# Decoder layer with expert retrieval: 19 gathered-row dot products placed earlier in VectorE's order

## The chip, the cores and the metric

One core of a Trainium2 chip. The core has five engines with a queue each that is executed in order: TensorE (PE in the profile), VectorE (DVE), ScalarE (ACT), GpSimd (POOL) and SyncE (SP), and 16 DMA engines that serve the transfers which SP, ACT and POOL issue. Engines wait for one another through semaphores. The metric is the device time in microseconds of one execution.

## The reference

A sequence of 1024 tokens (16 meta tokens are put ahead of it and dropped later), width 1024. A mixer (pooling and short convolution) is followed by a retrieval of experts:

```
q = xn @ w_query                          # 8 heads, two halves of 128
s = q . sub_keys                          # 128 scores for each half
s1, i1 = top_k(s half 0, 16); s2, i2 = top_k(s half 1, 16)
top_s, pos = top_k(s1[:, None] + s2[None, :], 16)
idx = i1 * 128 + i2 at pos;  gates = softmax(top_s)
u = expert_u[idx];  v = expert_v[idx]     # 128 experts a token, out of 16384
h = h + sum over k of gates * gelu(u . xn) * v
out = rmsnorm(h)
```

## The kernel before

The 1024 tokens are eight tiles of 128. The mixer runs in four groups of two tiles (`GRPS`, n = 0 to 3). For each group PE computes projections, output projection, queries and scores (`steps`); DVE does the elementwise part and, in the gaps, the ranking (top-16 and index arithmetic) of the two tiles of the group before. A plan written by a small program sets where: `FILL` names eight places in a group with a time each, `take` hands every place units of ranking until their costs (`COST`) reach that time, and `fill(n, where)` emits them. The last place of a group is "query", with 66 us.

The experts are then applied in two ways. For four of the eight tiles (the gathered ones) POOL fetches, for each of the 128 choices k, one row per token with an indirect DMA: a 128 x 1024 tile into a ring of eight slots (line 533). DVE multiplies and reduces it against xf (u table, line 969) or adds it into an accumulator (v table, line 980). These are the units "row", 1024 in all: `ROWS` has eight passes of 128; rows 0 to 255 are the u passes of the first two gathered tiles. `gathered_row` waits for the row's DMA (`row_in`), POOL waits for a free slot (`rows_used`).

The other four tiles (the dense ones) go over all 16384 experts: PE computes u . x for tiles of 128 experts (line 656, 128 tiles), ACT applies gelu (line 805), DVE multiplies with a table of gates (line 1030, "gate"), PE multiplies with v (line 668), DVE adds the result ("sum", line 1036). The tables of gates are in HBM. For two dense tiles POOL adds the gates into a zeroed table by 256 indirect scatter DMAs (line 508), which stand on POOL's queue ahead of every gather. For the other two the tables are built after the mixer: DVE normalises the routes (lines 984 to 988), PE transposes them (line 631), ACT copies them (line 773), and then 32 batches (`BATCHES`) of one-hot matrices follow. DVE makes the second one-hot of each batch (line 1168, eight instructions) and for even batches the first (line 1164); ACT makes the first of odd batches (lines 781 and 783); PE multiplies them (line 642), ACT copies the product (line 795), SP writes the table (line 457). Up to four batches are in flight (`HOTBUFS`).

SP then loads eight v tiles, waits until all table writes and all scatters have landed, and loads the gates and, behind them, the u tiles from the fifth on (lines 459 to 475). The first four u tiles are loaded earlier.

After the tables DVE follows `order`, a single list: the ranking of tiles 6 and 7 mixed with rows 0 to 255, then the other rows, and between them the 256 items "gate" and "sum", spread by the accumulated cost of the units.

Of the kernel before, what the change touches and what calls it, by code (L numbers as in the profile page):

```python
# [18 lines left out]
GRPS = SEQ // GW  # L19
# [5 lines left out]
HK = HEADS * TOPK  # L25
# [26 lines left out]
BATCHES = TABLED * P // HOTS  # L52
# [13 lines left out]


FILL = (("conv0", 4.0), ("conv1", 4.0), ("conv2", 4.0), ("conv3", 4.0), ("gate", 4.0), ("y", 6.0), ("outp", 20.0), ("query", 66.0))
DENSE_SPEED = 1.03


def program(nc, hT, x_rows, w_all, sub_keys, pool_w, small, rows_g, expert_u, expert_v, uT, out):
# [43 lines left out]
    for g in range(GROUPS):  # L116
        dense += [("piece", g, n) for n in range(SUMS)]
        first = VJ * (g + 1) + 2
# [4 lines left out]
    first_row = {s: HK * i for i, s in enumerate(ROWS)}  # L123
# [3 lines left out]
    with ctx:  # L127
        def sb(name, shape, dt=FP32):
            return ctx.enter_context(nc.sbuf_tensor(name, shape, dt))
# [34 lines left out]
        hots = at(12288, HOTBUFS * 2 * HOTS, KEYS).rearrange("p (c s t) j -> p c s t j", c=HOTBUFS, s=2)  # L164
# [30 lines left out]
        place = sb("place", [P, SCATTERED, HK], U32)  # L195
# [96 lines left out]

        COST = {"keys": 6.8, "cands": 1.4, "pairs": 6.2, "digits": 3.4, "pick": 3.9, "keep": 2.0, "spread": 1.5, "row": 1.35}

        def ranking_of(r):
# [1 line left out]
                    + [("digits", r, 0)] + [("pick", r, q) for q in range(4)] + [("keep", r, 0)])  # L299

        plan, to_rank = {}, []

        def take(us):
            got, spent = [], 0.0
            while spent < us and to_rank:
                unit = to_rank.pop(0)
                if unit[0] == "next place":
                    break
                got.append(unit)
                spent += COST[unit[0]]  # L310
                if unit[0] == "keep":
                    kept_at[unit[1]] = spent
            return got
# [5 lines left out]
        for n in range(GRPS):  # L319
            if n > 0:  # L320
                one, two = ranking_of(GT * (n - 1)), ranking_of(GT * (n - 1) + 1)
                if GT * (n - 1) in SCATTER_RANK:
                    a, b = SCATTER_RANK[GT * (n - 1)], SCATTER_RANK[GT * (n - 1) + 1]
                    two = two[:2] + [("spread", a, 0)] + two[2:] + [("next place", 0, 0), ("spread", b, 0)]
                to_rank += one + two
            for where, us in FILL:
                plan[n, where] = take(us)
                for kind, r, _ in plan[n, where]:
                    if kind == "keep" and r in SCATTER_RANK:
                        if where == "query":  # L330
                            late_by = int((kept_at[r] + 2.0) / QUERY_US)
                            after = ("query", n, late_by) if late_by < 4 else ("score", n, min(3, 2 * (late_by - 4) + 1))
                        else:
                            after = {"conv0": ("bcv", n, 1), "conv1": ("bcv", n, 2), "conv2": ("bcv", n, 3), "conv3": ("bcv", n, 4),
                                     "gate": ("bcv", n, 5), "y": ("bcv", n, 5), "outp": ("ynorm", n, 0)}[where]
                        exp_after[after].append(SCATTER_RANK[r])
        assert not to_rank

        first = [("row", r, 0) for r in range(2 * HK)]
        rank_last = ranking_of(6) + ranking_of(7)  # L340
        late = []
        for i, unit in enumerate(rank_last):
# [3 lines left out]
        for i, (table, t) in enumerate(ROWS[2:], 2):  # L346
# [8 lines left out]
            if table == "v":  # L355
                late.append(("total", t, 0))
                tail = t
        price = {"weight": 0.4, "gates": 3.0, "finish": 1.6, "total": 1.4, **COST}
        cost = np.cumsum([price[u[0]] for u in late])
        items = [("gate", a, 0) if kind == "tile" else ("sum", a, n) for kind, a, n in dense]  # L360
        order, done = [], 0
        for unit, c in zip(late, cost):
            order.append(unit)
            until = min(len(items), int(len(items) * c / cost[-1] * DENSE_SPEED))
            order += items[done:until]
# [6 lines left out]


        beside = {x: [] for x in range(KEYS)}
        x, early = 0, []
        for kind, a, b in order:
            if kind == "gate":
                x = a
# [5 lines left out]
            elif kind == "keep" and a == TILES - 1:  # L384

                beside[x] += [("exp", 0)] + [("dots", t) for t in early]
                early = None
# [444 lines left out]
        def _(dve):  # L832
# [208 lines left out]
                    nc.vector.scalar_tensor_tensor(out=sums[:, a, :], in0=sums[:, a, :], scalar=col[:, 5 + a:6 + a], in1=g_final[:],  # L1041
                                                   op0=ALU.mult, op1=ALU.mult).then_inc(d_out, 1)

            def fill(n, where):
                for u in plan[n, where]:
                    unit(*u)

            def norm_x(n):
# [108 lines left out]
            for b in range(BATCHES):  # L1157
                c = b % HOTBUFS
                if b % (P // HOTS) == 0:
                    dve.wait_ge(turned_out, b // (P // HOTS) + 1)  # L1160
                if b >= HOTBUFS:
                    dve.wait_ge(table_full, 2 * (b - HOTBUFS) + 2)
                if b % 2 == 0:
                    nc.vector.tensor_tensor(hots[:, c, 0], iota[:].unsqueeze(1).to_broadcast([P, HOTS, KEYS]),
                                            routeT[:, 0, b * HOTS:(b + 1) * HOTS].unsqueeze(2).to_broadcast([P, HOTS, KEYS]), ALU.is_equal)
                for t in range(HOTS):
                    k = b * HOTS + t
                    last = nc.vector.tensor_scalar(hots[:, c, 1, t, :], iota[:], routeT[:, 1, k:k + 1], routeT[:, 2, k:k + 1], ALU.is_equal, ALU.mult)  # L1168
                last.then_inc(hot_gated, 1)

            for u in order:
                unit(*u)
# [39 lines left out]
```

## Time and profile before

| | |
|---|---|
| median of 3 executions | 2730.79 us |
| lowest, highest | 2729.88, 2738.78 us |
| profiled execution, its span | 2729.88, 2728.1 us |
| PE busy | 2497.9 us (92%) |
| DVE busy | 1994.9 us (73%) |
| ACT busy | 300.8 us (11%) |
| POOL busy | 1654.8 us (61%) |
| DMA | 857.94 MB, mean 314 GB/s |

The span runs from the first to the last instruction. Busy shares are averages: the mixer takes the first 700 us, the tables and the end of the scatter the next 175, the dense and gathered work the rest. In an order-of-time view a row gives the start, the length, engine, line and operation of one instruction or of several merged ones (xcount); in brackets stands how long the engine was idle before it and what released it.

### The profile page before, as it was taken

To read this page: it belongs to the slowest core of one execution; us is meant where nothing else is said; L and a number is where in the kernel's file an instruction comes from. 1 tells how busy PE (TensorE), PEld (TensorE's weight loads), DVE (VectorE), ACT (ScalarE), POOL (GpSimd) and SP (SyncE) were. 2 spreads that over 40 slices of the span, in tenths; PEclk is the share of its full clock that TensorE was granted. 3 is DMA by queue.
4 is the path that set the end of the run, shared out by engine and by line. 5 is a ranking of instruction groups with operands and counts; after the bars stand their busy time and mean duration, and the time that the engine had idled before them with its cause. 6 is when DMAs were issued, how large, how long until landed. Compare 5 with 4: busy or idle time off the path is not lost.

```text
span 2728.1 us, 23888 instructions
## 1 busy us (share of the span) xinstructions
PE 2497.9 (92%) x7654; PEld 1403.9 (51%) x7654; DVE 1994.9 (73%) x4114; ACT 300.8 (11%) x527; POOL 1654.8 (61%) x1296
## 2 busy tenths in 40 slices
PE   7999999989772999999999999989899898999982
PEld 6888888878650444444444444434344343444431
DVE  2307877778661978877878797777878777797889
ACT  1112121111770000000000000000000000000000
POOL 0000377777776667656676576766657677675665
PEclk9999999999995999999999999999999999999996
DMA  6844556555695998978999999999999999999998
GB/s 262 330 167 159 170 141 163 151 123 137 142 228 188 354 350 298 403 286 330 380 335 419 376 411 412 372 403 396 412 403 378 413 355 400 397 411 406 397 377 345
DMA packets 287886, 857.94 MB, mean 314 GB/s; under 512 B 60305, under 2 KB 99217, under 8 KB 273169
## 3 DMA queue, kind: packets, MB, share of 16 engines
q0 software_dynamic: 185472, 541.28, 54.8%
q1 hardware_dynamic: 92016, 281.58, 27.4%
q10 hardware_dynamic: 10272, 33.56, 3.1%
q8 instruction: 61, 1.00, 0.1%
q14 instruction: 65, 0.52, 0.1%
HBM read 807.94 MB, written 48.37 MB: 314 GB/s over the span
## 4 chain that ended last, share of the span: by engine, by line
PE 30%; POOL 30%; DMA 20%; issue 14%; DVE 5%; ACT 1%; another core or an unknown queue 1%; DVEq 0%; ACTq 0%; SPq 0%; POOLq 0%
POOL ring L533 15%; POOL gate_tables L508 14%; DMA ring<-in_expert_v,idx 11%; PE pairs L656 10%; PE pairs L668 10%; PE pairs L550 6%; DMA ring<-in_expert_u,idx 6%; DVE arena L980 2%; DMA gate_tables<-gate,place 2%; PE pairs L593 2%; DVE xf L980 1%; DMA arena<-in_uT 1%; PE pairs L560 1%; PE pairs L581 0%
## 5 line engine op out<-in xcount | busy, mean ns | idle before, releaser
L656 PE MATMUL pairs<-arena 128*128 128x512 f32 x2048 | 887.1, 594 | 59.1 <-DMA arena<-in_uT 54.3
L668 PE MATMUL pairs<-arena 128*128 128x512 f32 x2048 | 897.1, 599 | 43.6 <-DVE arena L1030 43.6
L533 POOL DMA_INDIRECT ring<-in_expert_u,idx x512 | 673.5, 1315 | 333.2 <-DVE dots L969 212.6
L533 POOL DMA_INDIRECT ring<-in_expert_v,idx x512 | 565.2, 1104 | 284.6 <-issue 131.2
L969 DVE CUSTOM_DVE_ANT_0 junk<-ring,xf 128x1024 bf16<-128x1024 f32 x512 | 608.7, 1221 | 130.7 <-DMA ring<-in_expert_u,idx 127.2
L508 POOL DMA_INDIRECT gate_tables<-gate,place x256 | 409.7, 1601 | 440.8 <-DVE gate L988 310.6
L656 PEld LDWEIGHTS pairs<-arena 128*128 128x128 f32 x2048 | 390.3, 191 | 552.9 <-issue 496.7
L668 PEld LDWEIGHTS pairs<-arena 128*128 128x128 f32 x2048 | 392.5, 192 | 545.5 <-issue 545.5
L980 DVE SCALAR_TENSOR_TENSOR arena<-ring,arena 128x1024 f32<-128x1024 f32 x381 | 474.2, 1283 | 108.0 <-DMA ring<-in_expert_v,idx 105.8
L550 PE MATMUL pairs<-arena 128*128 128x272 f32 (+1 forms) x2048 | 464.2, 389 | 14.1 <-DVE arena L1054 7.4
L550 PEld LDWEIGHTS pairs<-arena 128*128 128x128 f32 x2048 | 391.8, 192 | 82.8 <-DVE arena L1054 7.8
L805 ACT ACTIVATE arena<-pairs 128x512 f32<-128x512 f32 x128 | 76.2, 597 | 1440.3 <-PE pairs L656 1161.9
L1030 DVE TENSOR_TENSOR arena<-arena 128x512 f32<-128x512 f32 x128 | 88.1, 689 | 112.5 <-DMA arena<-gate_tables 66.3
L980 DVE SCALAR_TENSOR_TENSOR xf<-ring,arena,xf 128x1024 f32<-128x1024 f32 x126 | 155.0, 1289 | 8.6 <-DMA ring<-in_expert_v,idx 7.9
L1036 DVE TENSOR_TENSOR arena<-arena,pairs 128x512 f32<-128x512 f32 x128 | 87.2, 681 | 68.5 <-PE pairs L668 49.8
L593 PE MATMUL pairs<-arena 128*128 128x256 f32 x512 | 113.5, 384 | 8.3 <-DVE arena L1098 8.3
L593 PEld LDWEIGHTS pairs<-arena 128*128 128x128 f32 x512 | 98.4, 193 | 23.4 <-issue 6.7
L642 PE MATMUL pairs<-arena 128*128 128x128 f32 x512 | 63.2, 283 | 27.5 <-ACT arena L795 20.7
L847 DVE MAX8 tops<-arena 128x8 f32<-128x128 f32 x128 | 27.9, 280 | 72.7 <-ACT arena L757 61.2
L642 PEld LDWEIGHTS pairs<-arena 128*128 128x128 f32 x512 | 60.4, 197 | 30.5 <-issue 24.7
L1168 DVE TENSOR_SCALAR arena<-iota,arena 128x128 f32<-128x128 f32 x256 | 68.4, 367 | 0.0
L969 DVE DVE_READ_ACCUMULATOR2_ANT dots<- 128x1 f32 x512 | 41.9, 82 | 0.0
(141 smaller groups left out, 959.2 us busy)
## 6 DMA issues: line engine op xcount, KB each, us to landing
arena<-in_w_all SPq DMA_DIRECT2D x80, 1024.0 KB
arena<-in_uT SPq DMA_DIRECT2D x128, 512.0 KB
arena<-in_expert_v SPq DMA_DIRECT2D x128, 512.0 KB
arena<-gate_tables SPq DMA_DIRECT2D x32, 1024.0 KB
gate_tables<-junk ACTq DMA_DIRECT2D x4, 4096.0 KB, 30.5
gate_tables<-arena SPq DMA_DIRECT2D x8, 2048.0 KB
ring<-in_expert_u,idx POOLq DMA_INDIRECT x512
ring<-in_expert_v,idx POOLq DMA_INDIRECT x512
```

The source lines that it names most:

```text
L508: nc.gpsimd.indirect_dma_start(out=g_flat, out_offset=bass.IndirectOffsetOnAxis(ap=place[:, t, k:k + 1], axis=0), in_=gate[:, t, k:k + 1], ...
L533: nc.gpsimd.indirect_dma_start(out=ring[:, r % RING, :], out_offset=None, in_=expert_u if table == "u" else expert_v, in_offset=bass.Indir ...
L550: last = nc.tensor.matmul(out_, w[:, k, c * P:(c + 1) * P], xn[:, k, :], start=(k == 0), stop=(k == KD - 1))
L593: last = nc.tensor.matmul(both[t][:, q * SUB:(q + 1) * SUB], yT[:, k, t * P:(t + 1) * P], w[:, k, :], start=(k == 0), stop=(k == KD - 1))
L642: last = nc.tensor.matmul(g_bank[(2 * b + m) % 4][:, q * KEYS:(q + 1) * KEYS], hots[:, c, 0, 4 * m + q, :], hots[:, c, 1, 4 * m + q, :], s ...
L656: last = nc.tensor.matmul(s_bank[x % 4], uslot[:, x % USLOTS, k * P:(k + 1) * P], xfT[:, k, :], start=(k == 0), stop=(k == KD - 1))
L668: last = nc.tensor.matmul(o_bank[n % 4], gated[:, x % GSLOTS, t * P:(t + 1) * P], vrows[:, j, half * 512:(half + 1) * 512], start=(j == 0) ...
L805: nc.scalar.activation(gated[:, x % GSLOTS, :], s_bank[x % 4], ACT.Gelu).then_inc(act_ready, 1)
L969: nc.vector.tensor_tensor_reduce(out=junk[:, r % 2, :], in0=row, in1=xf[:, t % 2, :], scale=1.0, scalar=0.0, op0=ALU.mult, op1=ALU.add, ac ...
L980: nc.vector.scalar_tensor_tensor(out=to[:, k % 2, :], in0=row, scalar=weight[:, k:k + 1], in1=h2 if k == 0 else to[:, k % 2, :], op0=ALU.m ...
L1030: nc.vector.tensor_tensor(s, s, gtab[a // GJ % 2][:, :, a % GJ, :], ALU.mult).then_inc(w_ready, 1)
L1036: nc.vector.tensor_tensor(piece, piece, o_bank[b % 4], ALU.add).then_inc(o_added, 1)
```

## The change

The planner may now also hand out row units. `take` gets a flag; with it, a place whose time is not yet used up when no ranking is left takes rows 0, 1, 2 and so on. The flag is set in the last group (n = 3) and for a new place after every odd hot batch ("hots", `HOT_FILL`, 1.0 us). The rows that were handed out are taken off the list `first` that feeds `order`. `early` is adjusted so that ACT's gelu over the dot products of a u pass is still placed if a whole pass was handed out.

```diff
+HOT_FILL = 1.0
...
-        def take(us):
+        rows = 0
+
+        def take(us, with_rows):
+            nonlocal rows
             got, spent = [], 0.0
-            while spent < us and to_rank:
-                unit = to_rank.pop(0)
-                if unit[0] == "next place":
+            while spent < us:
+                if to_rank:
+                    unit = to_rank.pop(0)
+                    if unit[0] == "next place":
+                        break
+                elif with_rows and rows < 2 * HK:
+                    unit = ("row", rows, 0)
+                    rows += 1
+                else:
                     break
...
-                plan[n, where] = take(us)
+                plan[n, where] = take(us, n == GRPS - 1)
...
-        first = [("row", r, 0) for r in range(2 * HK)]
+        for b in range(BATCHES):
+            plan["hots", b] = take(HOT_FILL, True) if b % 2 else []
+
+        first = [("row", r, 0) for r in range(rows, 2 * HK)]
...
-        x, early = 0, []
+        x, early = 0, [t for t in range(2) if first_row["u", t] + HK <= rows]
...
                 last.then_inc(hot_gated, 1)
+                fill("hots", b)
```

By the costs in the code the ranking of group 3 leaves room for three rows in the place "query" (rows 0 to 2), and each odd batch gets one (rows 3 to 18): 19 rows are handed out, and `order` starts with row 19. Line numbers below line 67 grow by 1, those from the planner on by up to 13: line 969 becomes 981, 984 becomes 996, 1164 becomes 1176.

DVE's queue at the end of the mixer, before: the last ranking unit (lines 947 and 948, what `keep` writes into `route`), the normalising of the routes and the first hot batches (`iota`, compared with the transposed routes in `arena`).

```order
L947 COPY route<-half_i 128x2x128
L948 TENSOR_TENSOR route<-best 128x128
L984 TENSOR_REDUCE gsum<-route 128x16
L986 RECIPROCAL gsum<-gsum 128x16
L988 TENSOR_TENSOR route<-route,gsum 128x256
```

The same place in the changed kernel, where `ISA junk,dots<-ring,xf` is the dot product of one gathered row and the row behind it stores its sum.

```order
L959 COPY route<-half_i 128x2x128
L960 TENSOR_TENSOR route<-best 128x128
L981 ISA junk,dots<-ring,xf 128x1024
L981 ISA dots 128x1
L981 ISA junk,dots<-ring,xf 128x1024
L981 ISA dots 128x1
L981 ISA junk,dots<-ring,xf 128x1024
L981 ISA dots 128x1
L996 TENSOR_REDUCE gsum<-route 128x16
L998 RECIPROCAL gsum<-gsum 128x16
L1000 TENSOR_TENSOR route<-route,gsum 128x256
```

Three rows have come between the ranking and the normalising.

DVE's queue at the hot batches, before, each pair of rows being two batches.

```order
L1164 TENSOR_TENSOR arena<-iota,arena 128x1024
L1168 TENSOR_SCALAR arena<-iota,arena 128x128 x16
L1164 TENSOR_TENSOR arena<-iota,arena 128x1024
L1168 TENSOR_SCALAR arena<-iota,arena 128x128 x16
L1164 TENSOR_TENSOR arena<-iota,arena 128x1024
```

And in the changed kernel.

```order
L1176 TENSOR_TENSOR arena<-iota,arena 128x1024
L1180 TENSOR_SCALAR arena<-iota,arena 128x128 x16
L981 ISA junk,dots<-ring,xf 128x1024
L981 ISA dots 128x1
L1176 TENSOR_TENSOR arena<-iota,arena 128x1024
L1180 TENSOR_SCALAR arena<-iota,arena 128x128 x16
L981 ISA junk,dots<-ring,xf 128x1024
```

One row has come behind each pair of batches. The queues of POOL, SP, PE and ACT hold the same instructions in the same order as before through the mixer and the tables.

## Rows read from the trace of the kernel before

**Rows 1.** Busy groups of POOL, 682 to 853 us (line engine op xcount | busy us, mean ns | idle)

```profile
L508 POOL DMA_INDIRECT gate_tables<-gate,place x82 | 130.7, 1594 | 41.7 <-issue 31.7 <-DMA gate_tables<-gate,place 10.0
```

**Rows 2.** POOL in order of time, 844 to 905 us (start us, us, what [idle before])

```profile
851.66 1.55 POOL L508 DMA_INDIRECT gate_tables<-gate,place  x1 [0.30 <-issue]
...
854.16 1.01 POOL L533 DMA_INDIRECT ring<-in_expert_u,idx  x1 [0.30 <-issue]
855.47 0.95 POOL L533 DMA_INDIRECT ring<-in_expert_u,idx  x1 [0.30 <-issue]
```

**Rows 3.** DVE in order of time, 672 to 712 us

```profile
680.41 0.28 DVE L948 TENSOR_TENSOR route<-best 128x128 f32<-128x128 f32 x1
702.12 0.42 DVE L984 TENSOR_REDUCE gsum<-route 128x16 f32<-128x256 f32 x1 [21.43 <-ACT route L767]
...
705.11 1.22 DVE L1164 TENSOR_TENSOR arena<-iota,arena 128x1024 f32<-128x1024 f32 x1 [1.70 <-ACT arena L773]
```

**Rows 4.** All engines in order of time, 780 to 880 us

```profile
788.25 3.81 PE L642 MATMUL pairs<-arena 128*128 128x128 f32 x32 [1.67 <-DVE arena L1168]
...
790.20 0.86 DVE L847 MAX8 tops<-arena 128x8 f32<-128x128 f32 x4
...
795.79 0.60 ACT L795 ACTIVATE arena<-pairs 128x512 f32<-128x512 f32 x1 [0.25 <-PE pairs L642]
...
796.49 27.70 PE L656 MATMUL pairs<-arena 128*128 128x512 f32 x64 [0.73 <-issue]
...
806.93 1.28 ACT L805 ACT_TABLE_LOAD   x1 [10.55 <-DMA gate_tables<-arena]
```

**Rows 5.** PE in order of time, 820 to 935 us

```profile
877.85 44.06 PE L656 MATMUL pairs<-arena 128*128 128x512 f32 x96 [53.66 <-DMA arena<-in_uT]
921.75 13.47 PE L668 MATMUL pairs<-arena 128*128 128x512 f32 x31
```

**Rows 6.** SP queue in order of time, 695 to 860 us

```profile
796.82 11.87 SPq L446 DMA_DIRECT2D arena<-in_expert_v  x8
854.68 0.80 SPq L451 DMA_DIRECT2D arena<-gate_tables  x2
...
856.00 2.63 SPq L440 DMA_DIRECT2D arena<-in_uT  x4
```

**Rows 7.** DVE in order of time, 844 to 905 us

```profile
861.84 0.69 DVE L1030 TENSOR_TENSOR arena<-arena 128x512 f32<-128x512 f32 x1 [66.35 <-DMA arena<-gate_tables]
863.57 1.23 DVE L969 CUSTOM_DVE_ANT_0 junk<-ring,xf 128x1024 bf16<-128x1024 f32 x1 [1.04 <-DMA ring<-in_expert_u,idx]
...
866.78 1.23 DVE L969 CUSTOM_DVE_ANT_0 junk<-ring,xf 128x1024 bf16<-128x1024 f32 x1 [1.98 <-DMA ring<-in_expert_u,idx]
...
893.11 1.22 DVE L969 CUSTOM_DVE_ANT_0 junk<-ring,xf 128x1024 bf16<-128x1024 f32 x1
...
894.26 1.22 DVE L969 CUSTOM_DVE_ANT_0 junk<-ring,xf 128x1024 bf16<-128x1024 f32 x1
```

**Rows 8.** DVE in order of time, 903 to 935 us

```profile
911.76 0.69 DVE L1030 TENSOR_TENSOR arena<-arena 128x512 f32<-128x512 f32 x1
```

**Rows 9.** Stretches (us, busy of PE, PEld, DVE, ACT, POOL, then PEclk, DMA share, GB/s)

```profile
590.00:600.00 10.00, 5.18 (x16) 3.93 (x15) 7.91 (x16) 0.69 (x1) 8.48 (x6) 0.66 0.22 0
725.00:740.00 15.00, 10.14 (x87) 9.65 (x86) 15.00 (x49) 14.79 (x35) 12.79 (x8) 1.00 0.95 215
2200.00:2400.00 200.00, 191.00 (x437) 83.43 (x436) 149.37 (x196) 9.87 (x17) 140.47 (x115) 0.97 1.00 391
```

**Rows 10.** The chain that ended last, in order of time

```profile
1416.31 20.61 PE pairs L656 x48
```

**Rows 11.** Busy groups, 1437 to 2612 us

```profile
L533 POOL DMA_INDIRECT ring<-in_expert_v,idx x424 | 468.7, 1105 | 245.0 <-DVE arena L980 124.0 <-issue 106.8 <-DVE xf L980 14.2
...
L533 POOL DMA_INDIRECT ring<-in_expert_u,idx x256 | 325.1, 1270 | 134.2 <-DVE dots L969 72.5 <-issue 61.1 <-DVE arena L980 0.6
```

**Rows 12.** POOL in order of time, 640 to 790 us

```profile
686.22 1.55 POOL L508 DMA_INDIRECT gate_tables<-gate,place  x1 [1.69 <-DMA gate_tables<-gate,place]
```

More of the change, by code:

```diff
@@ L1042, in unit, with fill @@
                                                    op0=ALU.mult, op1=ALU.mult).then_inc(d_out, 1)
-            def fill(n, where):
-                for u in plan[n, where]:
+            def fill(n, place):
+                for u in plan[n, place]:
                     unit(*u)
```

## The prediction

> **What bounds the kernel now.** I read the trace at the place where the edit puts work, not the page's shares, which average over stages. First POOL's groups and POOL in order of time. Between 682 and 853 us POOL does one thing: 82 of the 256 scatter instructions of line 508 (1.59 us each, 41.7 us of gaps) [rows 1]. The last starts at 851.66, and only behind it on the same queue stands the first gather of an expert row, at 854.16 [rows 2]. So no expert row can be in the ring before about 855 us, whatever VectorE (DVE) does.
>
> Then DVE around the routing tables. Its ranking ends at 680.41 + 0.28 = 680.7; it waits 21.4 us for ScalarE (ACT), normalises at 702.12 and starts the hot tables at 705.11 [rows 3]. Their last instruction is over at 790.20, where the next ranking unit begins: 85.1 us for 16 pairs of batches, 5.32 a pair. TensorE (PE) starts its first dense tile at 796.49, computes four tiles in 27.7 us (until 824.2) [rows 4], and then waits 53.7 us for a u tile, until 877.85 [rows 5]. That tile is held up on the SP queue behind the gate loads, which wait for the last scatter: gates at 854.68, tiles at 856.00 [rows 6]. DVE idles 66.4 us for those gates, until 861.84 [rows 7].
>
> So the tables are finished long before they are needed, and the scatter sets the start of the dense stage. After 877.85 the chain of waits lies on PE until 1416.31 + 20.61 = 1437 [rows 10]. From there it alternates between POOL's gathers, their DMA and DVE; a late stretch has PE busy 95%, the DMA share at 1.00 and 391 GB/s [rows 9]. There POOL gathers 424 + 256 = 680 rows in 1175 us, 1.73 us a row [rows 11].
>
> **What the change does.** It adds and removes no work. 19 of the 1024 row units of DVE (one multiply-reduce over 1024 columns each) move forward: three to the end of the last ranking fill, straight after the instruction of 680.41 and ahead of the normalising at 702.12, and one after each of the 16 odd hot batches. POOL's queue is not changed. Row 0 waits for its gather, and that gather stands behind the scatter. DVE executes in order, so at 680.7 it stops, and everything queued behind row 0 stops too: the normalising, for which PE's transposes wait, then ACT's copies, all 32 hot batches, the tables. In the kernel before all of that was done between 702 and 796, in the scatter's shadow; now it comes after it.
>
> **Step 1, when row 0 lands.** The trace has no gather on an otherwise idle DMA. Lower bound: the end of its issue, 854.16 + 1.01 = 855.2 [rows 2]. Upper bound: the 863.57 at which DVE starts it now, when 2 MB of gates, 2 MB of h2 and other rows are in flight beside it [rows 7]; in the changed kernel those loads are not issued yet. I build it from parts: 855.2, plus 1.7 for the completion that POOL waits for behind a scatter instruction [rows 12], plus two transfers of 0.52 MB (the xf tile and the row) at 391 GB/s, 1.3 us each: 859.6. Rows 1 and 2 follow at POOL's pitch of 1.31 (855.47 - 854.16; the upper bound is the 3.2 between rows 0 and 1 now [rows 7]), and the last takes 1.3: DVE is free at 859.6 + 2.6 + 1.3 = 863.5. The normalising, 702.12 before, is 161.4 us late; the 21.4 us wait for ACT is inside that and gone, since ACT's exponential will long be done. Tables start 3.0 later, at 866.5.
>
> The Trainium skill, "DMA: Bandwidth & Descriptors", section "Anatomy of one DMA — SWDGE (gpsimd) path", fits a software DMA as about 2.0 us plus bytes over 436e3 per us; for a row of 0.52 MB that would be 3.2 us, row 0 at about 857.4 and the result some 2 us earlier, by an estimate from that page.
>
> **Step 2, the tables.** A row in the middle of DVE work costs its pitch of 1.15 us (894.26 - 893.11) [rows 7]. It used to be that ACT was full in this stage (14.79 of 15.00 us, and DVE too, 15.00 [rows 9]), and ACT finished last: 795.79 + 0.60 against DVE's 790.20 [rows 4]. With a row a pair takes DVE 5.32 + 1.15 = 6.47 us, so DVE sets the pace alone. The rows are in the ring by then, since POOL's 1.3 us per gather is far quicker. Last hot batch: 866.5 + 85.1 + 15 x 1.15 = 968.9 (the sixteenth row comes behind it). Behind it PE needs half of the 3.81 us for its 16 matmuls, ACT 0.60, and the gaps of 0.25 and 0.73 [rows 4]: 3.5 us. First dense tile at 972.4, four tiles done at 1000.1.
>
> **Step 3, what is late next.** ACT saw the last table write land 10.5 us after its last copy [rows 4]; SP meanwhile issues eight v loads in 11.87 us [rows 6]. So gates leave SP at 972.4 + 0.3 + 11.9 = 984.6, tile 4 about 1.3 later. Ahead of tile 4 are 2.1 MB of gates, 2.1 MB of h2 and itself, 4.7 MB or 12 us at 391 GB/s, plus 1.7: it lands near 999.6. PE asks at 1000.1, so the 53.7 us wait goes. I cost this at nothing; if the cover fails it is up to 5 us. The first gate multiply follows the gate loads by 7.2 (861.84 - 854.68), at 992. The eighth came 49.9 us after the first (911.76 - 861.84 [rows 7, 8]), so by 1042; PE wants it after six more tiles, at 1000.1 + 41.6 = 1041.7. No margin is left, but eight rows are already in the ring, so again nothing, up to 5 us. Without an idle gap PE also keeps its clock: the six tiles after the gap took 44.06 us [rows 5] against 96 x 27.70 / 64 = 41.6 ungapped, 2.5 us back.
>
> Delay of PE's tile 4: 1000.1 - 877.85 = 122.2, less 2.5, is 119.7 us. Of the roughly 175 us by which the tables move, the former idle wait swallows 53.7.
>
> **Step 4, what comes back.** 19 of 1024 rows (1.9%) are no longer among the dense stage's. The items are spread by cost, so each stretch loses its share. Until 1437 PE sets the pace and nothing is gained. In the row-bound stretch 680 x 0.019 = 13 rows go: at 1.73 us each 22 us, by bytes (13 x 0.52 MB at 391 GB/s) 17. I take 20. Bounds: nothing if something else paces, 19 x 1.73 = 33 at most.
>
> **Sum.** The profiled execution took 2729.88 us (span 2728.1, 1.8 around it), 0.9 below the median of 2730.79. 2729.88 + 119.7 - 20 = 2829.6: I say 2829, 3.6% slower.
>
> **Rivals.**
> A, PE at half clock in the table stage. Matmuls of the stage cost 3.81 us a pair at granted clock 1.00 (the 2.4 GHz level); at 1.2 GHz they are about 7.6, over DVE's 6.47. For: PE will be busy 59% of a pair instead of 68% (10.14 of 15.00 us), and a stretch where it was busy 5.18 of 10 us was granted 0.66 [rows 9]. Against: at half clock it would be busy all the time, and the granted clock was 1.00 throughout 725 to 740 with gaps. Price 16 x 1.2 = 19: 2848.
>
> B, nothing comes back. For: PE is 95% busy even late. Against: the chain there runs over the gathers. Price 20: 2849.
>
> C, the scatter goes faster with DVE stopped. For: 82 instructions took 130.7 + 41.7 = 172.4 us [rows 1]; at the shortest pitch seen, 1.55 + 0.30, plus the 10.0 us of completion waits, they take 162. Against: most already run at that pitch beside a busy DVE. Price -10: 2819. The Trainium skill, "SBUF — State Buffer", section "SBUF: two separate sides", says that DVE in a two-port mode locks GpSimd out of writing descriptors; by that rule DVE's halt would speed the scatter. The trace shows at most those 10 us of it.
>
> D, not slower. DVE's halt speeds the scatter so much that the tables still end before PE needs them. The tables may end at most 53.7 us later than now without moving PE's 877.85, or about 74 with the 20 that come back, which asks for row 0 by 760 at the latest instead of 860. The 82 scatters would have to take 72 us, 0.9 each, while the shortest issue seen here is 1.55. Its price is nothing: 2730 or a little less.
>
> E, the change doesn't bring rows forward at all: row 0 runs at 859.6 instead of 863.6, so the "early" rows are hardly earlier. This is part of my forecast and no separate time.
>
> **How the numbers follow.** The forecast (2812 to 2846 with its own bounds: row 0 from -4 to +4, rows 1 and 2 up to +4, the rows in the tables hidden down to -15 if ACT paced them, late tile 4 or gates +5 each, step 4 from 0 to 33) has 0.66. A 0.11, B 0.12, C 0.08, D 0.01, and 0.02 for a fault of another kind. The range 2806 to 2854 holds the forecast's and most of A, B and C. A change under 0.3% (8 us) cannot be told from none here. Faster 0.01, same 0.01, slower 0.98.
>
> **What would show it.** In the changed trace: DVE idle some 175 us before its first multiply-reduce, released by the DMA of the ring from expert_u; PE idle from about 700 to 864; POOL's last scatter still near 852; first hot table near 866, last near 969, pairs 6.5 us apart; first dense tile near 972 and no 54 us wait for a u tile; the row-bound stretch some 20 us shorter. I am wrong if DVE runs through 680 to 860, if the tables end well before 960, or if PE still waits long for u tiles.

## The result

The changed kernel takes 2842.32 us (median of 4, 2841.74 to 2844.32) against 2733.62 us for the kernel before (median of 4, 2729.88 to 2738.78): a ratio of 1.0397, 95% interval 1.0377 to 1.0419, slower. The forecast was 2829, with a range from 2806 to 2854. The profiled execution of the changed kernel took 2827.21 us, 15 us less than its other executions; a second profile further down shows in which part of the execution the difference arises. Lines of the changed kernel are those of before plus 12 at the places named here (L969 is now L981, L508 is L520, L533 is L545, L656 is L668, L668 is L680).

The page of the changed kernel, its costliest groups (busy us, mean ns, idle before):

```profile
PE 2497.2 (88%) x7654; PEld 1408.6 (50%) x7654; DVE 1992.5 (71%) x4114; ACT 303.3 (11%) x527; POOL 1662.0 (59%) x1296
...
L668 PE MATMUL pairs<-arena 128*128 128x512 f32 x2048 | 883.4, 593 | 9.0 <-DMA arena<-in_uT 8.2
L981 DVE CUSTOM_DVE_ANT_0 junk<-ring,xf 128x1024 bf16<-128x1024 f32 x512 | 607.6, 1220 | 288.8 <-DMA ring<-in_expert_u,idx 286.5
...
L520 POOL DMA_INDIRECT gate_tables<-gate,place x256 | 405.0, 1582 | 438.3 <-DVE gate L1000 308.3
...
L643 PE MATMUL pairs<-ident,route 128*128 128x128 f32 x6 | 1.5, 427 | 161.9 <-DVE route L1000 161.9
```

The busy times hardly move: DVE had 1994.9 us and has 1992.5. What grows is idle time: 288.8 us ahead of the row products (130.7 before) and 161.9 us on PE ahead of line 643 (4.2 before), the transposes of the routes, which wait for DVE's normalising.

DVE in order of time, 670 to 880 us, beside [rows 3] (start, length, what, in brackets the idle time before it):

```profile
677.73 0.28 DVE L960 TENSOR_TENSOR route<-best 128x128 f32<-128x128 f32 x1
852.58 1.22 DVE L981 CUSTOM_DVE_ANT_0 junk<-ring,xf 128x1024 bf16<-128x1024 f32 x1 [174.56 <-DMA ring<-in_expert_u,idx]
...
857.18 0.42 DVE L996 TENSOR_REDUCE gsum<-route 128x16 f32<-128x256 f32 x1
...
860.12 1.23 DVE L1176 TENSOR_TENSOR arena<-iota,arena 128x1024 f32<-128x1024 f32 x1 [1.70 <-ACT arena L785]
...
866.51 1.21 DVE L1176 TENSOR_TENSOR arena<-iota,arena 128x1024 f32<-128x1024 f32 x1
...
872.90 1.21 DVE L1176 TENSOR_TENSOR arena<-iota,arena 128x1024 f32<-128x1024 f32 x1
```

DVE stands for 174.6 us in front of row 0. The normalising, at 702.12 before, runs at 857.18. From there each pair of batches takes 6.39 us (872.90 - 866.51), where it took 5.3.

POOL in order of time, 840 to 1010 us, beside [rows 2]:

```profile
844.42 1.55 POOL L520 DMA_INDIRECT gate_tables<-gate,place  x1 [0.30 <-issue]
...
846.91 1.01 POOL L545 DMA_INDIRECT ring<-in_expert_u,idx  x1 [0.30 <-issue]
...
866.86 1.68 POOL L545 DMA_INDIRECT ring<-in_expert_u,idx  x1 [4.70 <-DVE dots L981]
```

Row 0 is fetched as soon as the scatter has been issued, and runs 5.7 us after its issue began. Afterwards POOL waits for DVE, one row in 6.4 us, so the gathers never hold the tables up.

PE in order of time, 690 to 1120 us, beside [rows 4, 5]; line 654 is the tables, 668 the dense tiles, 680 the products with v:

```profile
863.45 5.27 PE L654 MATMUL pairs<-arena 128*128 128x128 f32 x32 [3.43 <-DVE arena L1180]
869.83 4.10 PE L654 MATMUL pairs<-arena 128*128 128x128 f32 x32 [1.12 <-DVE arena L1180]
876.21 5.46 PE L654 MATMUL pairs<-arena 128*128 128x128 f32 x32 [2.28 <-DVE arena L1180]
...
964.06 27.70 PE L668 MATMUL pairs<-arena 128*128 128x512 f32 x64 [0.73 <-issue]
1000.00 42.94 PE L668 MATMUL pairs<-arena 128*128 128x512 f32 x96 [8.24 <-DMA arena<-in_uT]
1042.78 55.10 PE L680 MATMUL pairs<-arena 128*128 128x512 f32 x128
```

The SP queue in order of time, 690 to 1010 us, beside [rows 6]:

```profile
964.39 12.21 SPq L458 DMA_DIRECT2D arena<-in_expert_v  x8
976.78 0.86 SPq L463 DMA_DIRECT2D arena<-gate_tables  x2
...
978.21 30.76 SPq L452 DMA_DIRECT2D arena<-in_uT  x5
```

The first dense tile comes at 964.06 instead of 796.49, 167.6 us later; the fifth at 1000.00 instead of 877.85, 122.2 us later. The difference is the wait for the fifth tile's load, 53.7 us before and 8.2 now. The load itself took as long in both: from its issue to PE's start 21.9 us before (856.00 to 877.85, [rows 5, 6]) and 21.8 now (978.21 to 1000.00).

### The profile page after: what moved, and what is told of

Its sections match the earlier page's. It is cut to its first block, busy times and chain, and to the rows that moved or that the text cites. A ratio compares the mean times of both kernels' runs of the same rounds, so it can differ in the third digit from the quotient of the medians.

```text
span 2825.5 us, 23888 instructions
## 1 busy us (share of the span) xinstructions
PE 2497.2 (88%) x7654; PEld 1408.6 (50%) x7654; DVE 1992.5 (71%) x4114; ACT 303.3 (11%) x527; POOL 1662.0 (59%) x1296
## 4 chain that ended last, share of the span: by engine, by line
PE 41%; POOL 23%; DMA 16%; issue 11%; DVE 7%; ACT 1%; SPq 0%; DVEq 0%; ACTq 0%; POOLq 0%
PE pairs L680 17%; PE pairs L668 15%; POOL gate_tables L520 14%; POOL ring L545 9%; DMA ring<-in_expert_v,idx 7%; DMA ring<-in_expert_u,idx 6%; PE pairs L562 6%; DVE arena L1180 2%; DMA gate_tables<-gate,place 2%; PE pairs L605 2%; DVE arena L992 2%; DVE junk L981 1%; DMA arena<-in_uT 1%; DVE arena L1176 1%; PE pairs L572 0%
## 5 line engine op out<-in xcount | busy, mean ns | idle before, releaser
L545 POOL DMA_INDIRECT ring<-in_expert_u,idx x512 | 684.8, 1338 | 428.0 <-DVE dots L981 308.2
L680 PE MATMUL pairs<-arena 128*128 128x512 f32 x2048 | 892.5, 597 | 33.0 <-DVE arena L1042 32.9
L668 PE MATMUL pairs<-arena 128*128 128x512 f32 x2048 | 883.4, 593 | 9.0 <-DMA arena<-in_uT 8.2
L981 DVE CUSTOM_DVE_ANT_0 junk<-ring,xf 128x1024 bf16<-128x1024 f32 x512 | 607.6, 1220 | 288.8 <-DMA ring<-in_expert_u,idx 286.5
L545 POOL DMA_INDIRECT ring<-in_expert_v,idx x512 | 565.8, 1105 | 282.4 <-DVE arena L992 131.3
L520 POOL DMA_INDIRECT gate_tables<-gate,place x256 | 405.0, 1582 | 438.3 <-DVE gate L1000 308.3
L680 PEld LDWEIGHTS pairs<-arena 128*128 128x128 f32 x2048 | 391.3, 192 | 531.7 <-issue 531.4
L668 PEld LDWEIGHTS pairs<-arena 128*128 128x128 f32 x2048 | 389.6, 190 | 499.6 <-issue 490.3
L643 PE MATMUL pairs<-ident,route 128*128 128x128 f32 x6 | 1.5, 427 | 161.9 <-DVE route L1000 161.9
L654 PE MATMUL pairs<-arena 128*128 128x128 f32 x512 | 73.5, 306 | 29.8 <-DVE arena L1180 29.8
```

The source lines that it names most:

```text
L520: nc.gpsimd.indirect_dma_start(out=g_flat, out_offset=bass.IndirectOffsetOnAxis(ap=place[:, t, k:k + 1], axis=0), in_=gate[:, t, k:k + 1], ...
L545: nc.gpsimd.indirect_dma_start(out=ring[:, r % RING, :], out_offset=None, in_=expert_u if table == "u" else expert_v, in_offset=bass.Indir ...
L654: last = nc.tensor.matmul(g_bank[(2 * b + m) % 4][:, q * KEYS:(q + 1) * KEYS], hots[:, c, 0, 4 * m + q, :], hots[:, c, 1, 4 * m + q, :], s ...
L668: last = nc.tensor.matmul(s_bank[x % 4], uslot[:, x % USLOTS, k * P:(k + 1) * P], xfT[:, k, :], start=(k == 0), stop=(k == KD - 1))
L680: last = nc.tensor.matmul(o_bank[n % 4], gated[:, x % GSLOTS, t * P:(t + 1) * P], vrows[:, j, half * 512:(half + 1) * 512], start=(j == 0) ...
L981: nc.vector.tensor_tensor_reduce(out=junk[:, r % 2, :], in0=row, in1=xf[:, t % 2, :], scale=1.0, scalar=0.0, op0=ALU.mult, op1=ALU.add, ac ...
```

## The experiments

All medians are over 4 to 12 executions, each batch beside the kernel before on the same chip (its medians are 2733.3 to 2734.7). "Fifth tile" is the start of PE's fifth dense tile in the profile, the last point before PE works without gaps. The last column is the delay of that point less the change of the median, which is read as what the moved rows give back later.

| kernel | rows moved | median us | against | fifth tile us | delay there | given back |
|---|---|---|---|---|---|---|
| before | 0 | 2733.6 | | 877.9 | | |
| changed | 19 | 2842.3 | +108.7 | 1000.0 | 122.2 | 13.5 |
| changed, second profile | 19 | 2838.2 | +104.1 | 999.9 | 122.0 | 17.9 |
| rows ahead of the normalising only | 3 | 2841.1 | +107.0 | 986.7 | 108.9 | 1.8 |
| rows in the hot batches only | 16 | 2829.3 | +95.2 | 989.2 | 111.3 | 16.1 |
| eight gathers before the second scatter | 19 | 2809.4 | +75.3 | 968.5 | 90.6 | 15.3 |
| half the scatter, nothing moved | 0 | 2683.6 | | 827.7 | | |
| half the scatter, rows moved | 19 | 2685.4 | +1.9 | 843.1 | 15.4 | 13.5 |
| eight gathers early, eight rows moved | 8 | 2749.1 | +15.8 | 903.4 | 25.6 | 9.7 |

The intervals of the ratios make each value of the last column uncertain by 6 to 9 us either way, so differences of a few us in it say nothing. About 1 us of it is PE's clock, as told in step 3 below. The delays don't vary so: they are read from one profile each, and two profiles of the changed kernel agree within 0.2 us.

### The changed kernel again

> The changed kernel once more, for a second profile, because its profiled execution (2827.2 us) is 15 us shorter than its other executions (2842). Theory (all of the loss arises before PE's fifth dense tile): that tile starts at 1000 +-3 us in this profile too, whatever the total, and the difference between executions lies in the later, row-bound stretch. Rival (the stop or the tables vary from run to run): the fifth tile moves by as much as the total, to about 1015 in an execution of 2842.

Measured: 2838.18 us (2834.55 to 2842.27), the profiled execution 2842.27. DVE in order of time in this profile, 845 to 880 us, and below it PE, 780 to 1300:

```profile
852.22 1.22 DVE L981 CUSTOM_DVE_ANT_0 junk<-ring,xf 128x1024 bf16<-128x1024 f32 x1 [170.80 <-DMA ring<-in_expert_u,idx]
```

```profile
964.69 27.71 PE L668 MATMUL pairs<-arena 128*128 128x512 f32 x64 [0.73 <-issue]
999.86 43.26 PE L668 MATMUL pairs<-arena 128*128 128x512 f32 x96 [7.47 <-DMA arena<-in_uT]
```

The fifth tile is at 999.86, 0.14 us from the first profile, in an execution 15 us longer. DVE reached row 0 some 3 us later than in the first profile (it stood for 170.8 us and not for 174.6), but the row came at 852.22 against 852.58, and the first dense tile at 964.69 against 964.06. So the end of the stop and the tables repeat within 0.7 us, and the difference between executions arises behind them. The same stretch of the row-bound stage in both, 1800 to 2000 us (busy of PE, PEld, DVE, ACT, POOL, PEclk, DMA share, GB/s), first the profile of 2827 us, then that of 2842:

```profile
1800.00:2000.00 200.00, 193.98 (x447) 85.39 (x447) 160.27 (x244) 7.47 (x13) 146.60 (x121) 0.98 1.00 393
```

```profile
1800.00:2000.00 200.00, 190.82 (x432) 83.27 (x431) 156.62 (x244) 6.88 (x12) 142.03 (x116) 0.97 0.99 384
```

The DMA is full in both, and moves 393 GB/s in one and 384 in the other. Why the rate differs between executions stays open.

### Only the rows ahead of the normalising

```diff
-HOT_FILL = 1.0
+HOT_FILL = 0.0
```

> Only the three rows ahead of the normalising are moved, none into the hot batches. Theory (the loss is the stop on row 0, and a row inside the tables costs a DVE pitch beyond ACT's 5.48 us a pair): DVE stops as before until about 853; the tables take 91 us from their first instruction to the first dense tile instead of 104, so the fifth dense tile comes about 12 us earlier, at 988; but only 3 rows instead of 19 are taken out of the row-bound stretch, 16 x 1.73 x 0.66 = some 18 us less given back. Total within 10 us of the changed kernel, 2835 to 2850. Rival (the rows inside the hot batches are what costs, by holding up PE and ACT): the total falls back to within 30 us of the kernel before, below 2770.

Measured: 2841.10 us (2837.23 to 2850.68), ratio 1.0409 (1.0377 to 1.0440). DVE in order of time, 850 to 960 us, and below it all engines, 940 to 960:

```profile
853.38 1.23 DVE L981 CUSTOM_DVE_ANT_0 junk<-ring,xf 128x1024 bf16<-128x1024 f32 x1 [174.26 <-DMA ring<-in_expert_u,idx]
...
860.57 1.23 DVE L1176 TENSOR_TENSOR arena<-iota,arena 128x1024 f32<-128x1024 f32 x1 [1.70 <-ACT arena L785]
```

```profile
943.74 3.81 PE L654 MATMUL pairs<-arena 128*128 128x128 f32 x32 [1.67 <-ACT arena L807]
...
951.98 8.39 PE L668 MATMUL pairs<-arena 128*128 128x512 f32 x19 [0.73 <-issue]
```

The stop is the same. The tables run at their old pace, from 860.57 to the first dense tile at 951.98 in 91.4 us (91.4 before, 103.9 in the changed kernel), so the fifth tile is 13.3 us earlier; the total is not, since 3 instead of 19 rows were moved. Rows inside the tables therefore cost about 13 us there, and the total gives about that back, as far as its interval tells (+-9 us here). The rival (below 2770) falls: three rows alone make the whole loss.

### Only the rows in the hot batches

```diff
-                plan[n, where] = take(us, n == GRPS - 1)
+                plan[n, where] = take(us, False)
```

> Only the 16 rows in the hot batches are moved; the normalising comes at 702 us as in the kernel before. Theory: the stop on row 0 moves two batches down, to about 711, and ends at the same 853, because its end is the scatter's. What had been done ahead of it (normalising, transposes, one pair of tables, about 9 us) is out of the way, so the fifth dense tile comes about 8 us earlier, at 992, and the total is 2830 to 2842. Rival (it matters that the three rows stand ahead of the normalising, for which PE and ACT wait): with them gone the total falls to that of the kernel before plus the rows' own time, below 2770.

Measured: 2829.28 us (2826.05 to 2832.32), ratio 1.0356 (1.0331 to 1.0382), just under the expected 2830 to 2842. DVE in order of time, 698 to 880 us:

```profile
702.22 0.42 DVE L996 TENSOR_REDUCE gsum<-route 128x16 f32<-128x256 f32 x1 [21.39 <-ACT route L779]
...
706.31 4.19 DVE L1180 TENSOR_SCALAR arena<-iota,arena 128x128 f32<-128x128 f32 x16
854.49 1.25 DVE L981 CUSTOM_DVE_ANT_0 junk<-ring,xf 128x1024 bf16<-128x1024 f32 x1 [143.99 <-DMA ring<-in_expert_u,idx]
```

The normalising is back at 702.22 and DVE stops one pair of batches later, for 144.0 us instead of 174.6, until nearly the same moment (854.5 against 852.6). Where DVE stops doesn't matter; how much table work is left behind the stop does.

### Eight gathers ahead of the second tile's scatter

```diff
             for t in range(SCATTERED):
                 pool.wait_ge(s_gates, t + 1)
+                if t == 1:
+                    load_xf(0)
+                    pool.wait_ge(routed, 1)
+                    for r in range(RING):
+                        gather(r)
                 for h in range(HEADS):
...
                 for k in range(HK):
+                    if HK * i + k >= RING:
+                        gather(HK * i + k)
```

> The changed kernel with the first eight gathers issued on POOL between the scatters of the first and of the second tile instead of behind both. Theory (the loss is table work left behind a wait for a gather queued behind the scatter): rows 0 to 7 are in the ring long before DVE asks; DVE does not stop at 681 but only at row 8, in batch 11, near 746 us, until the scatter's end, which is some 11 us later (8 gathers at 1.3), about 860. Of the tables 10 pairs at 6.4 us are left, 64 us instead of 102: the fifth dense tile near 968, the total about 32 us below the changed kernel, 2810 +-12. Rival (the stop doesn't hang on the gather's place on POOL's queue but on something else of the row, such as xf or the ring): DVE still stops at 681 and the total is at least that of the changed kernel, 2842 or more.

Measured: 2809.36 us (2804.11 to 2817.07), ratio 1.0291 (1.0259 to 1.0322), 33 us below the changed kernel. DVE in order of time, 675 to 885 us (L991 is the row, L1006 the normalising, L1190 the hot batches):

```profile
681.90 1.23 DVE L991 CUSTOM_DVE_ANT_0 junk<-ring,xf 128x1024 bf16<-128x1024 f32 x1 [0.24 <-issue]
...
703.24 0.42 DVE L1006 TENSOR_REDUCE gsum<-route 128x16 f32<-128x256 f32 x1 [17.81 <-ACT route L789]
...
739.43 4.23 DVE L1190 TENSOR_SCALAR arena<-iota,arena 128x128 f32<-128x128 f32 x16
865.17 1.23 DVE L991 CUSTOM_DVE_ANT_0 junk<-ring,xf 128x1024 bf16<-128x1024 f32 x1 [121.50 <-DMA ring<-in_expert_u,idx]
```

Row 0 runs without a wait at 681.90. DVE stops at row 8, the first whose gather still stands behind the scatter, for 121.5 us, and ten pairs of tables are left behind it. The xf tile had been loaded with the first eight rows, so row 8 lacks only its gather: the stop hangs on the gather's place on POOL's queue. The scatter's last instruction starts at 858.8 here, 14.4 us later than in the changed kernel, where the issue of the gathers and the xf tile takes 12.

### The same comparison without the late scatter

```diff
-            for t in range(SCATTERED):
+            for t in range(1):
                 pool.wait_ge(s_gates, t + 1)
...
-            for t in range(SCATTERED):
+            for t in range(1):
                 sp.wait_ge(scattered[t], 16 * HK)
```

The edit was made once to the kernel before and once to the changed one. It leaves out the scatter of the second scattered tile, so that tile's gates are missing from the table and the output is not that of the reference; in the pair of kernels only the place of the 19 rows differs.

> The kernel before, with the scatter of the second of its two scattered tiles left out (128 of 256 instructions; that tile's gates are missing from the tables). It is the partner of the next run. POOL is done scattering near 583 us, so the gates no longer wait for it but for the table writes: SP issues the v loads from 797 to 809, the gates then, and tile 5 of the dense stage starts some 22 us later, near 832 instead of 878. Total about 46 us below the kernel before, 2688 +-10.

> The changed kernel with the same half of the scatter left out. Theory (the placement of the 19 rows is bad only because their gathers stand behind a scatter that ends at 845 to 852 us): the gathers are issued near 583 us, DVE does not stop at 678, the tables run from 709 and the first dense tile comes at 813 (16 pairs at 6.4 us); the fifth near 849, 17 us behind the partner's, of which the 19 rows give back 15. Total within 10 us of the partner run without the second scatter, against 107 us between the two full kernels. Rival (rows in this place cost by themselves, by DVE's order or by the gathers' traffic beside the tables): the changed kernel stays more than 50 us behind its partner.

Measured: 2683.57 us (2682.11 to 2691.41) without and 2685.43 us (2684.43 to 2686.14) with the moved rows, ratios to the full kernel before of 0.9819 (0.9792 to 0.9846) and 0.9818 (0.9796 to 0.9840). POOL's scatter in the second of them, all of line 520 (durations in ns, first and last start), and DVE and PE in order of time, 680 to 1000 and 780 to 1500 us:

```profile
L520 POOL DMA_INDIRECT gate_tables<-gate,place x128: 1544/1553/2289, 310.8 to 581.9; - x128
```

```profile
699.33 0.42 DVE L996 TENSOR_REDUCE gsum<-route 128x16 f32<-128x256 f32 x1 [17.80 <-ACT route L779]
...
702.27 1.23 DVE L1176 TENSOR_TENSOR arena<-iota,arena 128x1024 f32<-128x1024 f32 x1 [1.70 <-ACT arena L785]
```

```profile
806.21 27.71 PE L668 MATMUL pairs<-arena 128*128 128x512 f32 x64 [0.73 <-issue]
843.14 44.52 PE L668 MATMUL pairs<-arena 128*128 128x512 f32 x96 [9.22 <-DMA arena<-in_uT]
```

With the scatter over at 582 us the same 19 rows at the same places cost 1.9 us, inside the intervals, where in the full kernels they cost 107. This is the experiment that decides it: neither DVE's new order nor the rows inside the tables make the loss, the wait does. The fifth tile is still 15.4 us late (843.1 against 827.7), and the total hardly shows it.

### Loading the u tiles ahead of the gates

> The kernel before (no rows moved) with the loads of u tiles 4 to 9 put on SP's queue ahead of the waits for the table writes and for the scatter. Theory (PE's idle 54 us before the fifth tile are only the queue place of its load; what follows is set by the gates): PE computes tiles 4 to 9 from 824 to 865, and then waits for the eighth gate multiply, which DVE reaches at about 910; the first v product starts 10 us earlier than the 921.8 of the kernel before. Total 2724 +-8. Rival (the u load is what bounds the start): the dense stage starts 54 us earlier and the total falls by 30 us or more.

> As the run before, and in DVE's list the first eight gate multiplies are put ahead of the first rows and ranking units. Theory (DVE's order then bounds the start): the gates land near 861 and the eight multiplies take 8 x 0.69 us, so the first v product starts near 868 instead of 922, 54 us earlier; since the later stretch is bound by the rows, whose first gather is still behind the scatter, only part arrives at the end: 2695 (2680 to 2715). Rival (the rows bound everything from 855 on, 1024 at 1.75 us): nothing arrives, 2725 or more.

```diff
+            for x in range(USLOTS, GSLOTS):
+                load_u(x)
             for c in range(STAGES):
                 sp.wait_ge(table_kept[c], 16 * ((TABLE_CHUNKS - 1 - c) // STAGES + 1))
...
-                    if a + USLOTS < KEYS:
+                    if GSLOTS <= a + USLOTS < KEYS:
```

and for the second, besides that:

```diff
+        lead = [("gate", x, 0) for x in range(VJ)]
+        order = lead + [u for u in order if u not in lead]
```

Measured: 2719.90 us (2711.76 to 2723.42), ratio 0.9940 (0.9922 to 0.9958), and 2721.60 us (2715.59 to 2725.87), ratio 0.9946 (0.9926 to 0.9965). PE in order of time in both, 780 to 1500 us, first the early loads (L658 the dense tiles, L670 the products), then with the gates first (L660, L672):

```profile
795.43 68.90 PE L658 MATMUL pairs<-arena 128*128 128x512 f32 x160 [0.73 <-issue]
867.46 1.10 PE L670 MATMUL pairs<-arena 128*128 128x512 f32 x2 [3.12 <-DVE arena L1032]
877.97 2.05 PE L670 MATMUL pairs<-arena 128*128 128x512 f32 x2 [9.42 <-DVE arena L1032]
...
910.89 52.76 PE L670 MATMUL pairs<-arena 128*128 128x512 f32 x116 [7.38 <-DVE arena L1032]
```

```profile
866.14 29.40 PE L672 MATMUL pairs<-arena 128*128 128x512 f32 x64 [3.08 <-DVE arena L1034]
930.94 29.84 PE L672 MATMUL pairs<-arena 128*128 128x512 f32 x64 [35.40 <-issue]
```

The early loads fill PE's 54 us of idle time, ten tiles in one piece from 795.43. The first product then starts at 867.46 and not near 911 as expected, because the code lets each of the eight tiles of a group wait for its own gate (`w_ready`), and the first product needs only the first. But DVE brings the gates one by one between rows, and PE runs freely only from 910.89, when the seventh and the eighth are there, so the total is as expected. With the gates first PE starts its products at 866.14 as forecast, and then stands 35.4 us; the profile names no releaser, but the code makes the fifth output piece wait for the first sum (`o_added`), and DVE's first sum starts at 930.2, behind its rows. The forecast total of 2680 to 2715 missed. The edit gains nothing over the early loads, and it is no test of whether the rows bound everything, since the sums came in between.

### The idea without the stop

```diff
-                elif with_rows and rows < 2 * HK:
+                elif with_rows and rows < RING:
```

on top of the eight early gathers; for the second kernel with the early u loads too.

> The idea of the change without its stop: the first eight gathers are issued between the two tiles' scatters, and only rows 0 to 7 are moved (three ahead of the normalising, five into the first five odd hot batches), since the ring holds eight. Theory: DVE stops nowhere between 678 and 790; the tables end as in the kernel before, a few us later at most, and are covered by the scatter, whose end comes about 10 us later (eight gathers at 1.25), near 859. That delays gates, fifth dense tile and all later gathers by 10 us; eight rows give back about 8. Total within 8 us of the kernel before, 2728 to 2744. Rival (rows ahead of or inside the tables cost by themselves): more than 2755.

> The same with the loads of u tiles 4 to 9 ahead of the waits on SP's queue. If the gain of that edit on the kernel before (15 us) and the effect of the eight early rows add up, the total is that of the run before less 15, 2715 to 2730, and no better than the early u loads alone (2720). Rival (eight rows already in the ring when the gates land take DVE's waits of about 2 us per row out of the time to the eighth gate, on which PE now hangs): 2700 to 2712.

> The early u loads on the kernel before, once more beside the two others on the same chip, for the comparison: 2720 +-4, 14 us below the kernel before.

Measured: 2749.14 us (ratio 1.0048, 1.0026 to 1.0071), 2728.41 us (0.9970, 0.9953 to 0.9987), and 2720.72 us (0.9951, 0.9932 to 0.9971). The scatter of the first of them, all of its line, and DVE, PE and SP in order of time, 660 to 800, 780 to 1000 and 780 to 1010 us:

```profile
L539 POOL DMA_INDIRECT gate_tables<-gate,place x256: 1542/1548/2665, 311.5 to 877.5; - x128
...
  DMA gate_tables<-gate,place: 52.9, 14
```

```profile
678.80 1.22 DVE L991 CUSTOM_DVE_ANT_0 junk<-ring,xf 128x1024 bf16<-128x1024 f32 x1 [0.24 <-issue]
...
700.09 0.42 DVE L1006 TENSOR_REDUCE gsum<-route 128x16 f32<-128x256 f32 x1 [17.76 <-ACT route L789]
```

```profile
797.39 27.71 PE L678 MATMUL pairs<-arena 128*128 128x512 f32 x64 [0.73 <-issue]
903.40 43.85 PE L678 MATMUL pairs<-arena 128*128 128x512 f32 x96 [78.30 <-DMA arena<-in_uT]
```

```profile
881.91 31.36 SPq L452 DMA_DIRECT2D arena<-in_uT  x5
```

DVE does not stop, and the first dense tile, 797.39, is 0.9 us later than before. But my forecast of a total within 8 us missed: the scatter's last start is 877.5 instead of 851.7 and not 10 us later. The gathers and their xf tile take 12 us of it; the rest is longer waits for completion (52.9 us in all, 37.9 before) and slower issues. The gathers alone don't make that rest: the kernel with eight early gathers and 19 moved rows has them at the same place, with waits of 37.9 us. The two differ in what runs beside the scatter's second half: here DVE doesn't stop, and the tables and the v loads fall into it, as they do in the kernel before without those gathers. What of that lengthens the waits stays open. The fifth tile is 25.6 us late, of which 9.7 don't reach the total. With the early u loads too the total lies in the expected 2715 to 2730, and the rival (2700 to 2712) falls. The early u loads alone are the best of the kernels that leave nothing out, 13 to 15 us below the one before in both batches.

## Why the prediction was right, and where it was not

The account of the loss held: a gather that stands behind the scatter on POOL, a wait for it on DVE, the tables behind that wait. Its numbers, step by step:

**Row 0 (step 1).** Forecast at 859.6, measured 852.58. The time from the gather's issue to the row was 5.7 us against 5.4; what was off is the scatter's end, 844.42 instead of 851.66. About 2.3 us of that were there from the start (the first scatter at 310.9 instead of 313.2), and of the other 5 most are rival C: from 700 us to its end an issue took 1.55 us in the mean, 1.60 before, which is 3 us over 72 issues, and the waits for completion were 1 us shorter. In that time DVE, PE and ACT stood still and no table was written; which of these helped isn't told apart.

The Trainium skill, "SBUF — State Buffer", section "SBUF: two separate sides", has DVE in a two-port mode lock GpSimd out of writing descriptors. The traces agree in sign, with those 3 us of some 150, and show no more than that; that this lock is the cause is not shown.

**The tables (step 2).** A pair took 6.39 us, forecast 6.47, and DVE set the pace: ACT idled 12.7 us there for PE. Rival A came about in part: the matmuls of a pair took 5.27 to 5.47 us in some pairs and 4.10 in others, and PE, which had stood for 161.9 us and came out of it at the lower of its two levels (1.2 GHz, granted 0.50 from 852 to 860 us), was granted 0.83 and 0.91 of the clock in the two stretches, means between that level and the full 2.4 GHz

```profile
860.00:900.00 40.00, 28.52 (x193) 26.79 (x192) 39.88 (x117) 34.85 (x84) 11.49 (x8) 0.83 0.72 220
900.00:960.00 60.00, 41.66 (x295) 38.80 (x296) 60.00 (x182) 52.77 (x122) 17.68 (x10) 0.91 0.85 247
```

but it stayed below DVE's 6.39 and cost nothing. The first dense tile came at 964.06, forecast 972.4.

**What is late next (step 3).** This step missed. I costed the load of the fifth tile at nothing, with 5 us at most if that failed, and had it land 14 us after its issue; it took 21.8 us (978.21 to 1000.00) and PE waited 8.2. The rows of the kernel before already held the right term: there the same load took 21.9 us from 856.00 to 877.85, with PE waiting for it all the while. I had put that whole wait down to the load's place on the queue. The eight v loads just ahead of it in the changed kernel, 4 MB issued until 976.6, are not what makes the 22 us by themselves: in the kernel before and in the one with eight moved rows (881.91 to 903.40, 21.5 us) they had been issued 47 us and more before, and gathers were in flight instead. In all nine profiles in which PE waits for this load it takes 21.1 to 22.9 us; what it is made of was not tried. So the cover that the tables had was not PE's idle 53.7 us but 46, the time that SP's queue stood between the last v load (796.82 + 11.87 = 808.7) and the gates (854.68, [rows 6]). The first dense tile moved by 167.6 us and the fifth by 122.2, which is 45.4 less, and in the other profiles with the full scatter and a stop the two differ by 45 to 47 too. The eighth gate, for which the prediction had PE wait at 1041.7, was no limit: DVE had multiplied the first at 989.72, and by the early u loads that one is enough for the first product.

That this step and step 1 cancelled is luck: the fifth tile came at 1000.00, forecast 1000.1. The clock gave back 1.1 us (42.94 against 44.06), not 2.5: PE had stood those 8.2 us, and was granted 0.62 of the clock from 1000 to 1004 us, a mean between its two levels.

**What comes back (step 4).** The term of 20 us came out smaller: 13.5 and 17.9 us for 19 rows in the two results, about 1 us of clock among them, 16.1 for 16 rows, 9.7 for 8 and 1.8 for 3. The sum had 20 / 19 = 1.05 us a row, the results 0.6 to 1.2. By the intervals of the ratios the two results for 19 rows are 8 to 19 and 10 to 24 us, so 20 is above the first and inside the second.

By the medians the 13 us between 2829 and 2842 are: 3.7 from the base (the profiled execution of before is 3.7 below the median of its four), about 1.4 from the clock, 7.7 from step 4 (122.15 - 1.12 - 108.70 = 12.3 instead of 20).

**The rivals.** D asked for row 0 by 760 us; it came at 852.6. B (nothing comes back) is ruled out by the last column of the table, whose intervals for 19 rows start at 8 and 10 us. The runs agree with that: the changed kernel and the one with three rows moved are 13.3 us apart at the fifth tile and within 3 us in the total.

The Trainium skill, "DMA: Bandwidth & Descriptors", section "Anatomy of one DMA — SWDGE (gpsimd) path", by whose fit a row would land 3.2 us after its issue, comes out short here: the trace shows 5.7, with the xf tile's transfer just ahead of it, and the measurement decides.

## What to carry to other kernels

Before work is moved forward into a gap of an engine, look up when its input is issued on the queue that fetches it, and what stands ahead of it there: an engine with a queue in order has no free gap for work whose data comes later. Work that lies in the shadow of another engine (here the tables, ready 46 us before they were missed) has only that much slack, and a wait put ahead of it eats it first and then costs in full. The slack is not the waiting engine's idle time (54 us here) but how much later the work may end before the next thing is late (46 us), since the load behind the wait takes its 22 us either way. And a planner that places work by cost alone, without the time its data arrives, will do this without a warning.

## What was not expected of the hardware

Two executions of one binary whose fifth dense tile starts within 0.2 us, at 1000 us, ended 15 us apart, with the DMA full in both and the rate 393 against 384 GB/s in one stretch: in a stage bound by transfers, a profile's total can stand 0.5% from the median though its first 1000 us agree. Eight gathers of 0.52 MB in the middle of 256 scatters moved the scatters' end by 14.4 us where DVE stopped behind them (858.8 against 844.4), not far from the 12 us of their issue, and by 25.8 us where it did not (877.5 against 851.7), with waits for completion 15 us longer in all.
